# Two moves in the expert loop: the picks of the next two pairs during gate and up, and a quarter of the scatter behind the transposes

**Profiler page.** How to read it: one execution, slowest core, us unless ns; L and a number is a source line. 1 busy time by engine, 2 the same in 40 slices (tenths; PEclk the granted TensorE clock), 3 DMA queues, 4 the chain that set the end, 5 groups by cost and what they waited for, 6 DMA issues and landing times. The chain is left out here.

```text
span 1462.3 us, 18937 instructions
## 1 busy us (share of the span) xinstructions
PE 1342.7 (92%) x7465; PEld 807.5 (55%) x7466; DVE 506.0 (35%) x888; ACT 414.4 (28%) x701; POOL 30.5 (2%) x60
## 2 busy tenths in 40 slices
PE   6999888899999999899998877899999999999995
PEld 3576665766566676567765435544444444444442
DVE  3315634363323345532556215122222222222222
ACT  4225432343423334443452112011111111111111
POOL 1000000010000001000000000000000000000000
PEclk9999998999999999999999997799999999999998
DMA  8863323256886546355420291289999999999990
GB/s 291 288 218 115 115 87 122 109 173 224 280 284 197 189 158 216 130 187 173 168 98 1 93 373 82 100 324 394 401 399 396 396 375 397 397 399 398 398 394 32
DMA packets 112395, 349.82 MB, mean 239 GB/s; under 512 B 5293, under 2 KB 32419, under 8 KB 104016
## 3 DMA queue, kind: packets, MB, share of 16 engines
q1 hardware_dynamic: 109928, 343.91, 62.0%
q10 hardware_dynamic: 2408, 5.11, 0.9%
HBM read 347.93 MB, written 1.07 MB: 239 GB/s over the span
## 5 line engine op out<-in xcount | busy, mean ns | idle before, releaser
L773 PE MATMUL bank<-weights,act_t 128*128 128x512 f32 x336 | 160.0, 625 | 18.2 <-DVE act_t L1930 9.3
L773 PEld LDWEIGHTS bank<-weights,act_t 128*128 128x128 f32 x336 | 66.2, 201 | 91.5 <-issue 89.8
L1268 PE MATMUL bank<-work,mem_t 128*32 128x512 f32 (+1 forms) x992 | 113.2, 594 | 0.0
L1268 PE MATMUL bank<-weights,mem_t 128*32 128x512 f32 (+1 forms) x992 | 113.2, 594 | 0.0
L2483 DVE TENSOR_TENSOR result_low<-bank,result 128x512 fp32r<-128x512 f32 x64 | 44.3, 692 | 133.4 <-ACT result L1806 133.4
L1968 DVE TENSOR_TENSOR weights_low<-weights,ffn_split_weights_high 128x1024 fp32r<-128x1024 f32 x58 | 68.1, 1221 | 39.2 <-ACT ffn_split_weights_high L1513 39.2
L2477 DVE SCALAR_TENSOR_TENSOR work<-work,small,bank 128x256 f32<-128x256 f32 x32 | 15.4, 480 | 186.4 <-ACT work L1783 186.4
L1783 ACT ACTIVATE work<-bank 128x256 f32<-128x256 f32 x32 | 12.3, 384 | 233.4 <-PE bank L1268 233.4
L1513 ACT ACTIVATE ffn_split_weights_high<-weights 128x1024 fp32r<-128x1024 f32 x58 | 57.9, 1050 | 51.6 <-DMA weights<-in_w_down 29.9
L1806 ACT ACTIVATE result<-bank 128x512 fp32r<-128x512 f32 x64 | 38.2, 597 | 109.4 <-PE bank L1283 109.4
L1268 PEld LDWEIGHTS bank<-weights,mem_t 128*32 128x32 f32 (+1 forms) x992 | 31.9, 111 | 67.1 <-issue 66.8
(11 more groups left out here) (395 smaller groups left out, 2323.1 us busy)
## 6 DMA issues: line engine op xcount, KB each, us to landing
work<-in_w_expert_gu SPq DMA_DIRECT2D x32, 2048.0 KB, 11.9
weights<-in_w_expert_gu SPq DMA_DIRECT2D x32, 2048.0 KB, 11.1
weights<-in_w_in SPq DMA_DIRECT2D x20, 2048.0 KB, 8.0
work<-in_w_expert_down SPq DMA_DIRECT2D x32, 1024.0 KB, 10.2
side_slot<-in_w_expert_down SPq DMA_DIRECT2D x32, 1024.0 KB, 7.5
side_slot<-in_w_ada SPq DMA_DIRECT2D x12, 2048.0 KB, 8.3
weights<-in_w_gate SPq DMA_DIRECT2D x11, 1024.0 KB, 5.5
weights<-in_w_up SPq DMA_DIRECT2D x11, 1024.0 KB, 8.0
```

Source lines behind the costliest of these rows:

```text
L773: mm = pe.e.matmul(k.bank[b][:, :], u.left[:, u.r0 + r, t * P:(t + 1) * P], k.slots[u.slot][:, r, :], start=u.start and r == 0, stop=u.sto ...
L1268: mm = e.matmul(k.bank[b][lo:hi, :], k.gathered[s][:, x, lo:hi], k.gu[s][:, own * k.KD + x, :], start=(x == 0), stop=(x == k.KD - 1))
```

**Old kernel.**

| | us |
|---|---|
| median of three runs | 1461.8 (1461.44 to 1462.18) |
| the profiled execution's own time | 1464.03 |
| its span in the profile | 1462.3 |
| TensorE busy in the span | 1342.7 (92%) |
| VectorE busy | 506.0 (35%) |
| ScalarE busy | 414.4 (28%) |
| mean DMA rate over the span | 239 GB/s |

**Reference program.**

```python
def swiglu_2(h, w_gu, w_down):
    gate, up = jnp.split(h @ w_gu, 2, axis=-1)
    return (jax.nn.silu(gate) * up) @ w_down

def expert_block(acc, blk):          # one expert, its own tokens
    tok, wts, e = blk
    out = swiglu_2(h_pad[tok], w_gu[e], w_down[e])
    return acc.at[tok].add(out * wts[:, None].astype(out.dtype)), None
...
return acc[:N] + swiglu_2(h, w_sh_gu, w_sh_down)
```

**Change tried.**

`tensor_scatter` can now do some of its four banks. Three quarters of the scatter stay ahead of the test. The wait for the gated rows and their two transposes move into both arms of the test. In the arm with only semaphore work the last quarter follows behind the transposes; in the other arm it stands at the front. On VectorE, the two comparisons that make `pick_both` move from behind the test to before the wait for the silu.

```diff
--- before.py
+++ after.py
@@ -1285,14 +1285,12 @@
         mm.then_inc(signal.sem, 1)
 
 
-def tensor_scatter(k, e, o, stop=False):
-    for t in range(NT):
-        for half in range(2):
-            cs = slice(half * UNIT, (half + 1) * UNIT)
-            b = k.bank[2 * t + half]
-            e.matmul(b[:, :], k.token_of[o][:, t, :], k.result[o][:, cs], start=False, stop=False, skip_group_check=True)
-            mm = e.matmul(b[:, :], k.token_of[o][:, t, :], k.result_low[o][:, cs], start=False, stop=stop,
-                          skip_group_check=True)
+def tensor_scatter(k, e, o, quarters=range(4), stop=False):
+    for b in quarters:
+        t, cs = b // 2, slice(b % 2 * UNIT, (b % 2 + 1) * UNIT)
+        e.matmul(k.bank[b][:, :], k.token_of[o][:, t, :], k.result[o][:, cs], start=False, stop=False, skip_group_check=True)
+        mm = e.matmul(k.bank[b][:, :], k.token_of[o][:, t, :], k.result_low[o][:, cs], start=False, stop=stop,
+                      skip_group_check=True)
     return mm
 
 
@@ -1313,20 +1311,26 @@
     if not first:
         e.wait_ge(S["moe_token_of"].sem, n.times(1, 0))
         e.wait_ge(S["moe_low"].sem, n.times(2, 0))
-        tensor_scatter(k, e, o)
+        tensor_scatter(k, e, o, range(3))
 
     load = e.value_load(k.most[0:1, bass.ds(n.at, 1)], min_val=0, max_val=TESTED_MAX)
     with e.If(load > 0):
+        if not first:
+            tensor_scatter(k, e, o, range(3, 4))
         with e.Fori(0, OVER_BLOCKS) as x:
             tensor_over(k, e, n, x)
+        e.wait_ge(S["moe_hidden"].sem, n.times(1, 1))
+        e.wait_ge(S["moe_token_of"].sem, n.times(1, 1))
+        tensor_turn_expert(k, e, s, n.banks[1]).then_inc(S["moe_turned"].sem, 1)
     with e.Else():
         if not first:
             e.wait_ge(S["over_tensor"].sem, n.times(OVER_T, 0))
         e.nop().then_inc(S["over_tensor"].sem, OVER_T)
-
-    e.wait_ge(S["moe_hidden"].sem, n.times(1, 1))
-    e.wait_ge(S["moe_token_of"].sem, n.times(1, 1))
-    tensor_turn_expert(k, e, s, n.banks[1]).then_inc(S["moe_turned"].sem, 1)
+        e.wait_ge(S["moe_hidden"].sem, n.times(1, 1))
+        e.wait_ge(S["moe_token_of"].sem, n.times(1, 1))
+        tensor_turn_expert(k, e, s, n.banks[1]).then_inc(S["moe_turned"].sem, 1)
+        if not first:
+            tensor_scatter(k, e, o, range(3, 4))
     if first:
         e.wait_ge(S["moe_picked"].sem, 4)
         e.wait_ge(S["over_vector"].sem, OVER_V)
@@ -2490,6 +2494,8 @@
     vector_weights(k, e, s, n.banks[1], n.room, S["moe_weighted"])
     e.wait_ge(S["moe_weighted"].sem, n.times(3, 3))
     vector_token_of(k, e, s, s).then_inc(S["moe_token_of"].sem, 1)
+    if s and not first and not final:
+        vector_select(k, e, k.pick_both, n.following, 2, UNEVEN, S["moe_picked"])
     e.wait_ge(S["moe_silu"].sem, n.times(1, 1))
     vector_hidden(k, e, s, n.banks[0]).then_inc(S["moe_hidden"].sem, 1)
 
@@ -2507,7 +2513,6 @@
         e.wait_ge(S["moe_gathered"].sem, 4)
         vector_gathered(k, e, 1, n.others[1]).then_inc(S["moe_gathered_v"].sem, 1)
     elif s and not final:
-        vector_select(k, e, k.pick_both, n.following, 2, UNEVEN, S["moe_picked"])
         for part in (1, 3):
             e.wait_ge(S["moe_gathered"].sem, n.half(4, 5 + part))
             e.tensor_copy(k.mem_t[:, 2 * part:2 * part + 2, :],
```

**Outcome.** The edit saved 1.2% of the run time.

The changed kernel took 1444.24 us (median of four runs, 1443.3 to 1445.57) against 1461.88 us for the kernel before on the same chip: 17.6 us less, a ratio of 0.988 with a 95% interval of 0.9863 to 0.9897 (15.1 to 20.0 us). The profiled execution's own time is 1443.3 us, its span 1441.6 us.

A forecast was written before the change was run, and what follows sets the result against it. TensorE was taken to set the pace of the expert pairs, busy 97.16 of 100 us. Idle time 7.6 + 7.3 = 14.9 us, less half a microsecond at the edges, gave 1461.8 - 14.4 = 1447.4 us, range 1444 to 1453 us.

The forecast's parts named there:

- The mechanism: Expert pairs: TensorE sets the pace and idles once a pair; scatter work fills even pairs' wait, early picks remove odd pairs'.
- its two sizes: Idle time of TensorE to be won: 7.6 us ahead of the project, 7.3 us ahead of the gather.
- the quarter is worth its own length: Even pairs, project's wait for ScalarE's copy: the quarter's two matmuls, 0.46 us of work, fill the wait of 0.47 us.
- the odd pairs win their idle time, 7.3 us: Odd pairs, gather's wait for VectorE's picks: picks made during gate and up are ready, winning 7.3 us in all.
- half a microsecond is lost at the pairs' edges: Pairs' edges: half a microsecond taken off the 14.9 us of idle time for what remains, leaving 14.4 us.
- The gated rows, needed two matmuls earlier, would come too late: Ahead of the transposes: a named risk that the gated rows come too late and eat gain; no size given.
- TensorE's test, with six matmuls queued ahead of it in place of eight, would show: TensorE's test, strongest contrary case: 0.79 us in each of 31 pairs, 24.5 us lost, 1471.9 us; slower by over 0.2%: 0.06.
- The transfers would be asked for more than the 393 GB/s of before: Expert-pair loop: a named risk, about 3% more than 393 GB/s asked for, where the DMA share is already 0.96.
- each part acts on one kind of pair: Expert pairs: the quarter fills the project's wait in even pairs, 7.6 us; the picks remove the gather's in odd, 7.3 us.

**Why the prediction was right.**

The forecast was 1447.4 us, 14.4 us less; measured were 1444.24 us, 17.6 us less. The mechanism was right and one of its two sizes was too small. The range began at 1444 us: the median lies just inside it, and two of the four runs, at 1443.3 and 1443.9 us, lie below. That the range still held is partly luck.

**The main cause.** TensorE sets the pace of the 32 expert pairs, and in each but the first it stood still once at a place that the change removes or shortens. In 15 odd pairs the gather of later pairs' tokens waited for VectorE's picks; in 15 even pairs, and in the last pair, the project (the multiplication by the down weights) waited for ScalarE's copy of the transposed rows. The distance from one pair's silu to the next pair's shows what each part won. Making the picks during gate and up took 0.72 us from each odd stretch (an odd pair's silu to the next even pair's): with that part alone the kernel went from 1462.28 to 1451.58 us. Putting a quarter of the scatter behind the transposes took 0.46 us from each even stretch (an even pair's silu to the next odd pair's): with that part alone, 1455.55 us. By count, 15 x 0.72 + 16 x 0.46 = 18.2 us. Two lines of the changed kernel, an odd pair, show how early the picks now are made:

```profile
1198.90 0.75 DVE L2454 TENSOR_TENSOR pick_both<-ada_acc 128x384 fp32r<-128x384 f32 x2
...
1206.40 0.28 PE L1252 MATMUL bank<-pick_both,token_rows 128*128 128x256 f32 x1
```

The two comparisons are over 6.75 us before the gather's first matmul starts.

**That the quarter is worth its own length.** It was forecast that its two matmuls, started 0.23 us apart, would fill 0.46 us of the project's wait. Held: 13.92 to 13.46 us from an even pair's silu to the odd pair's, the same with the quarter moved alone.

**That the odd pairs win their idle time, 7.3 us.** This is the term that was mis-sized. It was taken as the idle time ahead of the gather, some 0.48 us in each of 15 odd pairs; the pairs won 0.72 us each, 10.8 us in all by count. Idle time is counted from the modelled end of the instruction before, here the transposes, whose row is 0.38 us long. With the picks alone moved, the gather's first matmul starts 0.13 us after the transposes' start, where it was 0.86 us. A quarter of a microsecond of each wait thus stood in the profile as busy time. Before the change TensorE was busy for 97.16 of 100 us, and still the 31.95 us of two pairs (1202.48 to 1234.43) were shortened by 1.18 us, which is 3.7%. The Trainium skill, "Perfetto Trace Analysis", section "Identifying the Most-Contended Engine", says that a matmul's busy share is not a good measure of how close TensorE is to its roofline (the best that it can reach), because pipelined instructions look smaller in the trace. The trace agrees that the busy share misleads, by these 3.7%, but its rows err the other way: the transposes' row of 0.38 us looks larger than the 0.13 us after which the next can start.

The even pairs hid the same quarter of a microsecond: before the change the project started 0.85 us after the transposes (1204.31 to 1205.16), a wait of 0.72 us when the 0.13 us that the two transposes need are taken off. There it made no difference to the sum, because the quarter brings only its own 0.46 us as long as the wait is long enough for it. In the changed kernel some of the rest is still there, and the page's idle column doesn't show it. The timeline of all engines in the changed kernel, an even pair:

```profile
1222.09 0.48 DVE L2481 SCALAR_TENSOR_TENSOR work<-work,small,bank 128x256 f32<-128x256 f32 x1 [5.80 <-ACT work L1787]
...
1222.80 0.39 PE L1292 MATMUL bank<-result_low,token_of 128*128 128x512 f32 x1
...
1223.03 0.38 PE L1275 MATMUL bank<-ident,work 128*128 128x128 f32 x2
...
1223.16 0.48 PE L1291 MATMUL bank<-result,token_of 128*128 128x512 f32 x1
...
1223.48 0.40 PE L1292 MATMUL bank<-result_low,token_of 128*128 128x512 f32 x1
...
1223.88 3.64 PE L1283 MATMUL bank<-work 128*32 128x512 f32 x32
```

The project still starts 0.85 us after the transposes, and 0.40 us after the last scatter matmul, where the scatter's matmuls follow each other every 0.23 us: by that spacing an estimated 0.17 us a pair are left. That is less than 0.72 - 0.46 us, because behind the transposes the first of the two matmuls takes 0.32 us to the next start (1223.16 to 1223.48) and not 0.23 us. By these starts the two need an estimated 0.55 us there, more than the 0.47 us that stood as idle time. So the quarter's term came out in full only because this wait, too, was longer than the idle column said; the forecast had not seen that.

**That half a microsecond is lost at the pairs' edges.** This was taken off the sum without a row behind it, and the traces show no such loss: from the first silu to the last the time fell by 17.8 us, where the count without the last pair gives 15 x 0.72 + 15 x 0.46 = 17.7 us.

**What could have eaten the gain.** Three things were named. The gated rows, needed two matmuls earlier, would come too late: they don't. VectorE's product starts 0.42 us after the silu (1221.67 to 1222.09) and takes 0.48 us, and the transposes start at 1223.03, in step with the scatter's spacing of 0.23 us. TensorE's test, with six matmuls queued ahead of it in place of eight, would show, up to the 0.79 us that VectorE loses at its own: it doesn't show at all; the transposes start 0.23 us after the matmul before them (1222.80 to 1223.03), as they did (1204.08 to 1204.31). The transfers would be asked for more than the 393 GB/s of before: they delivered 408 GB/s, and with a sixth of the traffic left out the kernel took 1442.94 us (one run) and the stretches stayed the same to 0.02 us.

**That each part acts on one kind of pair.** The forecast set the quarter against the project's wait and the picks against the gather's, and that is how it is: with the picks alone moved the odd stretch is 17.29 us, with both parts 17.31 us, so the quarter does nothing there; with the quarter alone moved the odd stretch stays at 18.0 us, because the picks, which come no earlier, still start the gather.

**What to carry to other kernels.**

Size a wait of TensorE from starts, not from the idle column: the distance from the start of the instruction ahead of the wait to the start of the one behind it, less their distance where nothing waits. Independent work put into a wait brings at most its own length, while an input made ready early enough brings the whole wait; ask of each pair of instructions which of the two the change does. To see what a loop won, take one instruction that comes once in each turn, and compare its spacing in both traces; that also sets apart what the stages before the loop differ by from one execution to the next.

**What the runs showed that was not expected.**

A DMA share of 1.00 at 408 GB/s did not mean that the transfers set the pace: with half of the down weights not loaded, at 344 GB/s and a share of 0.88, the loop ran at the same speed to 0.02 us a stretch. How much faster TensorE could become before the transfers bind was not tried.
